# Cutting the sample-batch convolution of a ConvFFN into three pieces spread over the main loop

## The edit

`small_ffn(j)` did a block's small convolution in one piece, in the middle of loop step j - 2. It is cut into `small_A` (copy out of PSUM, history columns, new state), `small_B` (three taps, `Esave`) and `small_C` (silu and product). Step j now lists `small_B(j + 1)` after its matmuls, `small_A(j + 2)` after the tail of the block before, and `small_C(j)` at its end. The operations are the same; their order on each engine is not.

```diff
-            def do_small(j):
+            def small_mm(j):
                 slot = get_slot(j, LA - 1 if j >= LA else j)
                 gsm = galloc()
                 for half in range(2):
                     mm_feat(slot, half, aTs, askeys, NSM, sub(gsm, half), gsm)
-                small_ffn(j, gsm)
+                return gsm
             if small:
                 for jj in range(LA):
-                    do_small(jj)
+                    small_A(jj, small_mm(jj))
+                small_B(0)
             for j in range(NFF):
...
-                if small and j + LA < NFF:
-                    do_small(j + LA)
+                gsm_next = small_mm(j + LA) if (small and j + LA < NFF) else None
+                if small and j + 1 < NFF:
+                    small_B(j + 1)
...
                 if prev_tail is not None:
                     prev_tail()
+                if gsm_next is not None:
+                    small_A(j + LA, gsm_next)
...
                 prev_tail = tail
+                if small:
+                    small_C(j)
             prev_tail()
-        def small_ffn(j, gsm):
-            xi = x3ctr[0] % 2
-            x3ctr[0] += 1
-            x, t = X3p[xi], T3p[xi]
...
+        def small_bufs(j):
+            xi = j % 2
+            return X3p[xi], T3p[xi], ("X3N", xi), ("X3H", xi), ("T3", xi), (j, NFF + j)
+
+        def small_A(j, gsm):
+            x, t, kx, kxh, ktt, cs = small_bufs(j)
...
+        def small_B(j):
+            x, t, kx, kxh, ktt, cs = small_bufs(j)
...
+        def small_C(j):
+            x, t, kx, kxh, ktt, cs = small_bufs(j)
```

More of the change, by code:

```diff
@@ L776, in stage3 @@
                 prev_tail = tail
+                if small:
+                    small_C(j)
             prev_tail()
-        def small_ffn(j, gsm):
-            xi = x3ctr[0] % 2
-            x3ctr[0] += 1
-            x, t = X3p[xi], T3p[xi]
-            cs = (j, NFF + j)
-            kx, kxh, ktt = ("X3N", xi), ("X3H", xi), ("T3", xi)
+        def small_bufs(j):
[3 more added lines that the diff above has]
+            x, t, kx, kxh, ktt, cs = small_bufs(j)
             P.op("act", lambda e: e.activation(out=x[:, :, :, 2:6],
```

## The program it belongs to

```python
h = _rmsnorm(x, norm_ffn)
up = h @ w_up                                       # 1024 -> 2 * 2816
upc, new_ffn = _causal_dwconv(up, prev_ffn, ffn_conv_w)
upc = upc + ffn_conv_b
val, gate = upc[..., :D_FF], upc[..., D_FF:]
x = x + (jax.nn.silu(gate) * val) @ w_down
```

## Where the time went without the edit

| what | value |
|---|---|
| time, median of 2 runs | 959.79 us (954.55 to 965.03) |
| the profiled execution: its time, its span | 966.63 us, 965.1 us (core 6) |
| spans of the eight cores | 933.1 to 965.1 us |
| PE, DVE, ACT, POOL busy | 79%, 50%, 41%, 38% of the span |
| chain that ended last | PE 40%, DMA 18%, ACT 13%, issue 12%, DVE 9%, POOL 6% |

### Its profile

How to read it: one execution, slowest core, us unless ns; L and a number is a source line. 1 busy time by engine, 2 the same in 40 slices (tenths; PEclk the granted TensorE clock), 3 DMA queues, 4 the chain that set the end, 5 groups by cost and what they waited for, 6 DMA issues and landing times.

```text
span 965.1 us, 13400 instructions; the slowest of 8 cores (933.1 to 965.1 us)
## 1 busy us (share of the span) xinstructions
PE 758.3 (79%) x3712; PEld 341.2 (35%) x3712; DVE 485.6 (50%) x844; ACT 391.0 (41%) x808; POOL 370.9 (38%) x573
## 2 busy tenths in 40 slices
PE   0358767576768797979999995788889978788995
PEld 0124333232333342434433442333334434333442
DVE  1173544555554235436665363555663455577822
ACT  3232443444444322145555331444554324555621
POOL 5065135444443005305676022236662052266500
PEclk9988988888889887778899997989999999899998
DMA  9999939977786318929999549849998199399912
GB/s 190 200 98 131 134 40 135 89 67 69 67 71 57 98 66 181 119 29 85 119 123 123 99 141 144 85 45 113 119 139 111 71 178 101 29 124 126 116 42 102
DMA packets 266026, 100.82 MB, mean 104 GB/s; under 512 B 251726, under 2 KB 256206, under 8 KB 265954
## 3 DMA queue, kind: packets, MB, share of 16 engines
q0 software_dynamic: 257280, 70.93, 78.2%
q1 hardware_dynamic: 8674, 29.04, 9.4%
HBM read 160.85 MB, written 10.01 MB: 177 GB/s over the span
## 4 chain that ended last, share of the span: by engine, by line
PE 40%; DMA 18%; ACT 13%; issue 12%; DVE 9%; POOL 6%; SPq 0%; DVEq 0%; POOLq 0%; ACTq 0%
PE G L447 22%; PE G L655 8%; PE G L656 8%; DMA wslot<-w_up 8%; DMA wslot<-w_in 6%; DMA xrot<-xp 4%; POOL wslot L372 3%; ACT arena L746 2%; ACT hbuf L390 2%; DVE T3p L805 2%; PE TR L412 2%; ACT arena L771 1%; ACT T3p L799 1%; ACT hbuf L402 1%; ACT hb L390 1%
## 5 line engine op out<-in xcount | busy, mean ns | idle before, releaser
L447 PE MATMUL G<-aT,wslot 128*128 128x512 bf16 x1408 | 350.9, 408 | 78.4 <-DVE arena L762 51.1
L447 PEld LDWEIGHTS G<-aT,wslot 128*128 128x128 bf16 x1408 | 139.9, 103 | 275.6 <-issue 166.9
L372 POOL DMA_DIRECT2D wslot<-w_up x176 | 159.0, 906 | 90.9 <-PE G L447 86.3
L746 ACT ACTIVATE arena<-G,cst_sb 128x512 f32<-128x512 f32 x176 | 133.9, 774 | 135.8 <-PE G L447 135.8
L753 DVE SCALAR_TENSOR_TENSOR arena<-G,cst_sb,arena 128x512 f32<-128x512 f32 x176 | 130.5, 750 | 100.4 <-ACT Esave L769 56.0
L447 PE MATMUL G<-hT,wslot 128*128 128x512 bf16 x512 | 131.1, 418 | 34.1 <-DMA wslot<-w_in 22.8
L773 POOL TENSOR_TENSOR actT<-arena 128x512 bf16<-128x512 f32 x88 | 96.0, 1090 | 148.5 <-ACT arena L742 66.0
L655 PE MATMUL G<-w_down_sb,actT 128*128 128x512 bf16 x352 | 137.2, 390 | 0.0
L656 PE MATMUL G<-w_down_sb,actT 128*128 128x512 bf16 x352 | 137.2, 390 | 0.0
L762 DVE SCALAR_TENSOR_TENSOR arena<-G,cst_sb,arena 128x512 f32<-128x512 f32 x176 | 125.5, 745 | 4.6
L447 PEld LDWEIGHTS G<-hT,wslot 128*128 128x128 bf16 x512 | 52.7, 105 | 107.8 <-issue 71.2
(11 more groups left out here) (111 smaller groups left out, 633.3 us busy)
## 6 DMA issues: line engine op xcount, KB each, us to landing
wslot<-w_up POOLq DMA_DIRECT2D x176, 256.0 KB, 8.1
wslot<-w_in POOLq DMA_DIRECT2D x64, 256.0 KB, 12.9
xrot<-xp SPq DMA_DIRECT2D x16, 512.0 KB, 9.0
x<-xp SPq DMA_DIRECT2D x16, 512.0 KB, 8.9
yp<-x SPq DMA_DIRECT2D x16, 512.0 KB, 2.9
w_down_sb<-w_down POOLq DMA_DIRECT2D x11, 512.0 KB, 11.5
w_out_sb<-w_out POOLq DMA_DIRECT2D x4, 512.0 KB, 25.7
stf_sb<-st_ffn SPq DMA_DIRECT2D x1, 704.0 KB, 8.2
```

The source lines that it names most:

```text
L372: P.op("pool", lambda e, slot=slot, c0=c0, src=src: e.dma_start(out=wslot[slot][:, :, c0:c0 + 128], in_=src.rearrange("(k p) n -> p k n", ...
L447: ins = e.matmul(out_ap, lhsT=wslot[slot][:, k, half * 128:(half + 1) * 128], rhs=rhsT[:, k, 0:ncols], start=(k == 0), stop=(k == nk - 1))
L746: P.op("act", lambda e, tp=tp, g=g, c=c, h=h: e.activation(out=tp[:, h, 2:514], in_=G[g][:, :], func=AF.Identity, scale=cc(C_FW + 3 * c), ...
```

## Forecast, written ahead of the run

A ring through the in-order engines was taken to bound the step at 7.86 us, and TensorE at 5.4 us after the change. 20 x (7.86 - 5.4) = 49 us, less 6 us, leaves 43 us of gain: 917 us, range 899 to 936.

## On the chip

The kernel now needs 5.7% less time.

The new kernel takes 911.65 us (median of 11 runs) against 967.06 us (10 runs) of the kernel before; the ratio is 0.9431, with a 95% interval of 0.9354 to 0.9509. That is 55 us, or 47 to 62 us by the interval. The profiled execution of the new kernel took 900.25 us, with a span of 898.7 us on its slowest core, core 5.

What follows compares the result with a forecast made beforehand.

Steps and rivals of the forecast that it cites:

- The ring bounds the step: Stage 3 of strip 0: waits through in-order GpSimd, ScalarE and VectorE, not a full engine, set the 7.86 us step.
- TensorE then bounds the step, at 5.4 us: Stage 3 of strip 0, new order: TensorE's matmuls set the step, 5.2 us to nearer 5.6 by clock, taken as 5.4.
- 3.85 us for a main block: TensorE's main matmuls per step: 84.67 us over 22 steps, at a clock of 0.97.
- 1.32 us for the small matmuls: TensorE's small matmuls per step, added to 3.85 us for 5.2 us in all.
- The ring of the new order: Stage 3 of strip 0 after the change: waits through ScalarE and GpSimd, about 4.6 us, estimated from busy times.
- 20 steps gain, less 6 us for the first: Stage 3 of strip 0: 20 x (7.86 - 5.4) = 49 us, less 6 for first steps loading `w_down`, leaves 43.
- The strongest way to the other side: Weights landing after 13 us, not 8.1, keep steps near 7 us, kernel about 943 us; chance 0.09 for within 2%.
- 43 us forecast: Whole gain forecast, in stage 3 of strip 0: 49 us less 6, all on the path to the end.

## Afterwards

### Why the prediction was right, and where it was luck

The main cause of the gain is that a ring of waits through GpSimd, ScalarE and VectorE, 7.91 us a step, was cut at both places where the main block waited for the small one; what is left takes 4.82 us a step, and from block 9 to 19 alone that is 30.9 us. Each cut alone leaves a shorter ring: with only the silu and product moved to the end of the step it is 6.37 us and the kernel 2.9% faster, with only the history columns moved forward 6.72 us and 2.1% (1.5 to 2.8% by its interval), with both 5.7%. How much hung on the history columns behind GpSimd's product and weight issues is shown by the kernel of before with nothing but these copies moved to ScalarE: 5.82 us a step and 3.7% faster. GpSimd's queue stays in that ring, now in front of `Esave`, so this is the price of that one wait and not of the queue.

- *The ring bounds the step, and the change opens it.* Right, as above. TensorE was not the limit before: two neighbouring steps took 7.85 and 7.86 us, the one with its clock at 1.00, the other at 0.78 (windows; busy PE, PEld, DVE, ACT, POOL; granted clock, DMA share, GB/s). The predicted time was 917 us, with 899 to 936; measured 911.65.

```profile
211.11:218.96 7.85, 5.37 (x38) 2.41 (x36) 4.07 (x9) 3.33 (x10) 3.66 (x7) 1.00 0.77 68
218.96:226.82 7.86, 4.57 (x27) 2.49 (x28) 4.00 (x9) 3.34 (x11) 3.66 (x7) 0.78 0.74 66
```

- *TensorE then bounds the step, at 5.4 us.* This was wrong, and the term was mis-sized. It added 3.85 us for a main block and 1.32 us for the small matmuls, and allowed for a lower clock. The 3.85 are 84.67 us of TensorE in strip 3 over 22 blocks, but that window holds 375 matmuls, and 23 of them belong to stage 4. The 352 of the blocks alone took 79.88 us, or 3.63 a block (after the window: busy PE and PEld, granted clock, DMA share, GB/s):

```profile
826.00:920.00 94.00, 79.88 (x352) 33.75 (x352) 0.97 1.10 102
```

  The 1.32 us come from a step at half the clock; at the full clock it is 0.78. In the new kernel TensorE starts a block, the small matmuls included, every 4.07 us where nothing holds it up.
- *The ring of the new order, about 4.6 us through ScalarE and GpSimd, lies below TensorE.* It is the other way round. The step is 4.82 us, a ring that the prediction did not add up: the first tap of a block waits until VectorE's small product has left one of two buffers. With a third buffer undisturbed steps took 4.50 us, by a ring through ScalarE and GpSimd, close to the forecast 4.6.
- *20 steps gain, less 6 us for the first, which also load `w_down`.* Too optimistic for those steps. From block 0 to 9 some 16 us were forecast, and 11.6 were gained. In the new kernel the weights held these blocks: TensorE idled 11.9 us for them between 142 and 180 us, and the chain of waits has two landings there:

```profile
142.48 14.38 DMA wslot<-w_up
...
161.46 17.67 DMA wslot<-w_up
```

  With the history copies on ScalarE, or with a third buffer, there are two such landings as well. With only the silu and product late there is one, and with only the history columns forward none: there the blocks were held by its ring, 7.41 us a step while GpSimd also issued `w_down`.
- *The strongest way to the other side: weights that land 13 us after issue hold steps near 7 us.* It came true for a while. From block 4 to 9 a step took 7.7 us (7.9 before), so nearly nothing was gained there. The last of `w_down` was issued at 157.3 us, and such a load took up to 19.8 us to land; after that the DMA had only `w_up` to carry, and from block 9 on a step took 4.82 us.
- *Left out of the sum:* the opening. Before, the small convolutions of three blocks ran in one piece before the first main copy; now it starts 9.3 us earlier.

The errors cancel only in part: too much for the first steps, against too little for the late ones (25 us forecast, 30.9 measured) and nothing for the opening. The sum is 43 us forecast, 51.6 us traced up to the next stage, 55 us measured. The rest, about 4 us, is smaller than the interval of the ratio and was not traced. That 911.65 us lies so near to 917 is luck in part: the 43 us were taken from 959.79 us, the median of two runs, where ten runs gave 967.06, and this makes up for 7 of the 12 us of gain that the sum missed.

### What to carry to other kernels

Where no engine is full, add up the ring: follow the wait from an engine back to that engine one step later, with what each in-order queue holds in front. Here the step was 7.86 us, no engine was busy for more than 4.76, and the cheapest cut moved two copies of 0.2 us to another queue. The Trainium skill (Perfetto Trace Analysis, Identifying Performance Opportunities) says that "improving Trainium kernels involves improving the performance of the **most-contended engine**". This case differs: TensorE was the busiest engine of the step, its work stayed the same, and the kernel got 5.7% faster. When a ring is opened, look at once at what lies just under it, here a two-buffer ring at 4.83 us, a second ring at 4.50, TensorE at 4.07, and weights issued only two steps ahead. And when a window's busy time is divided by a count of blocks, count its instructions first: 23 of another stage made TensorE's term 0.2 us a step too long.

### What the runs showed of the hardware

**The waits had slowed TensorE as well, in some steps.** TensorE in two neighbouring steps of the kernel before, and four windows inside the second (us; busy PE, PEld, DVE, ACT, POOL; granted clock, DMA share, GB/s):

```profile
216.19 0.78 PE L447 MATMUL G<-aTs,wslot 128*128 128x84 bf16 x16
...
222.25 2.62 PE L447 MATMUL G<-aT,wslot 128*128 128x512 bf16 x8 [3.56 <-DVE arena L762]
224.67 1.32 PE L447 MATMUL G<-aTs,wslot 128*128 128x84 bf16 x16
```

```profile
222.15:223.15 1.00, 0.90 (x5) 0.46 (x6) 0.50 (x1) 0.00 (x0) 1.00 (x2) 1.00 0.00 0
223.15:224.15 1.00, 1.00 (x4) 0.35 (x3) 0.00 (x0) 0.00 (x0) 1.00 (x3) 0.55 0.00 0
224.15:225.15 1.00, 1.00 (x9) 0.63 (x8) 0.00 (x0) 0.58 (x2) 0.57 (x3) 0.50 0.32 20
225.15:226.15 1.00, 1.00 (x14) 0.79 (x12) 0.95 (x4) 0.23 (x1) 0.00 (x0) 0.50 1.62 161
```

TensorE had idled 3.56 us before 222.25. It starts at the full clock, and in the next window the granted clock falls to half, 1.2 in place of 2.4 GHz, just when the small matmuls run: 1.32 us for what took 0.78 us one step earlier, and takes 0.78 us in the new kernel's late step, both at a clock of 1.00. The Trainium skill (TensorE: Matmul & The Clock Gate, What's actually happening) names these two speeds, chosen by how busy TensorE was recently; the trace agrees, with 0.50 and 1.00. So a part of the busy time of a starved TensorE can go away with the starving, and one step is too few to take it from.

**The DMA's rate differed with what it carried.** With the engines' share at 1.25 to 1.28 the new kernel moved 136 to 137 GB/s while `w_down` was loading beside `w_up`, and 112 GB/s, at a share of 1.21, in the last 63 us of the stage, when `w_down` was in. Which property of the two transfers does it, or whether it is the transfers at all, was not tried.
